# Weight buffers kept over the stages of a decoder layer, and deeper store buffers in its first fused stage

## The diff under test

The two weight buffers become one tensor that lives for the whole program, with two semaphores that count on over all stages. A stage that ends asks for the first chunks of the next one: the first fused stage and the front stage for two chunks of `w_out`, the output stages for one chunk of `w_q`. The front stage still loads its own chunks of `w_in` in halves, now into the shared tensor, and the stage of the experts uses that tensor as its second set of value rows. In the first fused stage the store buffers go from two to four, the turning of the weights of positions moves from the start to step 28 of 44 and the first mixing product that waits for it is that of the third head, and the loads of cached values of five samples are issued one chunk earlier. No arithmetic changes. The diff, without changes that only pass names on:

```diff
@@ -253,9 +253,7 @@
             for j in range(2):
-                col = Blocks().column(2 * j)
-                sp.dma_start(w[:, j], w_in[0].rearrange("(k p) n -> p k n", p=P)[:, :, col:col + CK])\
-                  .then_inc(w_ready[j], 16)
+                weights.load(sp, w_in, j, Blocks().column(2 * j))
@@ -374,6 +372,23 @@
+class Weights:
+    def __init__(self, ctx, nc):
+        self.w = ctx.enter_context(nc.sbuf_tensor("weights", [P, 2, KD, CK], F32))
+        self.ready = [nc.alloc_semaphore(f"weights_ready{j}") for j in range(2)]
+        self.view = lambda matrix: matrix[0].rearrange("(k p) n -> p k n", p=P)
+    def load(self, eng, matrix, c, col):
+        eng.dma_start(self.w[:, c % 2], self.view(matrix)[:, :, col:col + CK]).then_inc(self.ready[c % 2], 16)
+    def wait(self, eng, before, c):
+        eng.wait_ge(self.ready[c % 2], 16 * (before + c // 2 + 1))
 class TurnedProduct:
...
@@ -481,10 +496,13 @@
     LAST_PART = 2 * HALF
+    DEEP = 4
+    WEIGHTS_AT, HALF_UNITS = 28, 2
     UNIT_STEPS = (20, 21, 22, 23, 37, 38, 39, 40, 41, 42)
...
     PRODUCTS = 29
-    w_view = w_in[0].rearrange("(k p) n -> p k n", p=P)
+    w = weights.w
     with Stage(nc, name) as m:
@@ -493,7 +511,7 @@
         colT = m.sb("colT", [P, W])
-        kn, sn = m.sb("kn", [P, 2, CK]), m.sb("sn", [NS, 2, CK])
+        kn, sn = m.sb("kn", [P, DEEP, CK]), m.sb("sn", [NS, DEEP, CK])
         scores, probsT = m.sb("scores", [P, 2, KEYS]), m.sb("probsT", [P, KEYS])
...
@@ -572,23 +591,24 @@
                 sp.wait_ge(S["placed"], 2 * c + 2)
-                sp.dma_start(proj_d[SEQ:TOK, col:col + CK], sn[:, c % 2]).then_inc(stored_s[c % 2], 16)
+                sp.dma_start(proj_d[SEQ:TOK, col:col + CK], sn[:, c % DEEP]).then_inc(stored_s[c % DEEP], 16)
                 if kind == "k":
-                    sp.dma_start(proj_d[0:P, col:col + CK], kn[:, c % 2]).then_inc(stored_k[c % 2], 16)
+                    sp.dma_start(proj_d[0:P, col:col + CK], kn[:, c % DEEP]).then_inc(stored_k[c % DEEP], 16)
                 if kind == "v":
...
-                for j in range(2):
-                    sp.wait_ge(stored_s[j], 16 * ((c + 1 - j) // 2))
+                for j in range(DEEP):
+                    sp.wait_ge(stored_s[j], 16 * chunks_before(c, "qkv", j))
...
                 if c < STEPS // 2:
-                    sp.dma_start(w[:, c % 2], w_view[:, :, B.column(2 * c):B.column(2 * c) + CK])\
-                      .then_inc(w_ready[c % 2], 16)
+                    weights.load(sp, w_in, c, B.column(2 * c))
+                elif c < STEPS // 2 + 2:
+                    weights.load(sp, w_out, c, (c - STEPS // 2) * CK)
                 while next_part < PARTS and next_part - RING < parts_at(min(2 * c - 3, STEPS)).stop:
@@ -619,10 +639,11 @@
                           .then_inc(S["self_in"], 16)
-                if c == 21:
+                if c == 20:
                     sp.wait_ge(ada.part_used, PARTS)
...
                         load_value(b)
+                if c == 21:
                     sp.wait_ge(S["q_used"], NS)
...
@@ -679,9 +700,11 @@
         def _(act):
-            act.wait_ge(S["w_turned"], 1)
-            nc.scalar.copy(wT[:], psZ.rearrange("p (b k) -> p b k", b=GM_HEADS)).then_inc(S["w_set"], 1)
-            nc.scalar.copy(bT[:], psO[:, 0:GM_HEADS]).then_inc(S["w_set"], 1)
+            def keep_weights():
+                act.wait_ge(S["w_turned"], 1)
+                nc.scalar.copy(wT[:], psZ.rearrange("p (b k) -> p b k", b=GM_HEADS)).then_inc(S["w_set"], 1)
+                nc.scalar.copy(bT[:], psO[:, 0:GM_HEADS]).then_inc(S["w_set"], 1)
             act.wait_ge(S["zeroed"], 6)
@@ -740,6 +763,8 @@
                     position(at_step[s])
+                if s == WEIGHTS_AT + 1:
+                    keep_weights()
                 if 2 <= s < STEPS + 2 and B.kind(s - 2) == "g":
@@ -775,14 +800,14 @@
                 if kind in "qkv":
-                    after(dve, stored_s[a % 2], 16 * (a // 2))
+                    after(dve, stored_s[a % DEEP], 16 * chunks_before(a, "qkv", a % DEEP))
                     if kind == "k":
-                        after(dve, stored_k[a % 2], 16 * chunks_before(a, "k", a % 2))
-                        nc.vector.tensor_copy(kn[:, a % 2, half], psB[:, 0:P])
+                        after(dve, stored_k[a % DEEP], 16 * chunks_before(a, "k", a % DEEP))
+                        nc.vector.tensor_copy(kn[:, a % DEEP, half], psB[:, 0:P])
                     if kind == "v":
...
                         nc.vector.tensor_copy(v[:, col:col + P], psB[:, 0:P])
-                    nc.vector.tensor_copy(sn[:, a % 2, half], psB[0:NS, P:2 * P]).then_inc(S["placed"], 1)
+                    nc.vector.tensor_copy(sn[:, a % DEEP, half], psB[0:NS, P:2 * P]).then_inc(S["placed"], 1)
                     return
@@ -905,10 +930,13 @@
         def _(pe):
-            pe.wait_ge(S["w_masked"], 1)
-            for h in range(GM_HEADS):
-                nc.tensor.transpose(psZ[:, h * P:(h + 1) * P], wn[:, h], ident[:])
-            nc.tensor.transpose(psO[:, 0:GM_HEADS], bn[:], ident[0:GM_HEADS, 0:GM_HEADS]).then_inc(S["w_turned"], 1)
+            def turn_weights():
+                pe.wait_ge(S["w_masked"], 1)
+                pe.wait_ge(S["normalised"], HALF_UNITS)
+                for h in range(GM_HEADS):
+                    nc.tensor.transpose(psZ[:, h * P:(h + 1) * P], wn[:, h], ident[:])
+                nc.tensor.transpose(psO[:, 0:GM_HEADS], bn[:], ident[0:GM_HEADS, 0:GM_HEADS]).then_inc(S["w_turned"], 1)
@@ -930,7 +958,7 @@
                 pe.wait_ge(S["placed"], HALF * (h // 4 + 1))
-                if h == 0:
+                if h == HALF_UNITS:
                     pe.wait_ge(S["w_set"], 2)
@@ -957,7 +985,7 @@
                 if s % 2 == 0:
-                    pe.wait_ge(w_ready[c % 2], 16 * (c // 2) + 16)
+                    weights.wait(pe, 0, c)
                 after(pe, S["copied"], s - 1)
@@ -971,6 +999,8 @@
                         spatial(head_of(s - 4))
+                    if k == 4 and s == WEIGHTS_AT:
+                        turn_weights()
                     if k == 9 and s:
...
@@ -1234,6 +1264,9 @@
                                  [:, :, p * P:(p + 1) * P]).then_inc(fold_in[j], 16)
+            for c in range(2):
+                sp.wait_ge(S["block_done"], STEPS - 2 + 2 * c)
+                weights.load(sp, w_out, c, c * CK)
             n = 0
...
@@ -1665,12 +1696,17 @@
+            def chunk_used(c):
+                if product:
+                    product.wait_for(sp, product.full, c + 1)
+                else:
+                    sp.wait_ge(acc_full[c % 2], NTL * (c // 2 + 1))
             for c in range(CHUNKS):
-                if product:
-                    product.wait_for(sp, product.full, c - 1)
-                else:
-                    after(sp, acc_full[c % 2], NTL * (c // 2))
-                sp.dma_start(w[:, c % 2], w_view[:, :, c * CK:(c + 1) * CK]).then_inc(w_ready[c % 2], 16)
+                if c >= 2:
+                    chunk_used(c - 2)
+                    weights.load(sp, w_out, c, c * CK)
                 if ada:
@@ -1679,10 +1715,9 @@
                     load_mods(sp, mods_d, SC2, vec[SC2], mod_in[SC2])
-            if product:
-                product.wait_for(sp, product.full, CHUNKS)
-            for j in range(0 if product else 2):
-                sp.wait_ge(acc_full[j], NTL * CHUNKS // 2)
+            chunk_used(CHUNKS - 2)
+            weights.load(sp, w_q, 0, 0)
+            chunk_used(CHUNKS - 1)
             load_mods(sp, mods_d, SH2, vec[SH2], mod_in[SH2])
@@ -1803,7 +1838,7 @@
                 for j in range(2):
-                    pe.wait_ge(w_ready[j], 16 * i + 16)
+                    weights.wait(pe, before, 2 * i + j)
                     if product:
...
@@ -1962,7 +1996,8 @@
                     after(sp, acc_full[b], c - 1)
-                sp.dma_start(w[:, c % 2], w_view[:, :, c * CK:(c + 1) * CK]).then_inc(w_ready[c % 2], 16)
+                if c:
+                    weights.load(sp, w_q, c, c * CK)
                 if ada:
@@ -2096,7 +2131,8 @@
         scores, scores_s = m.sb("scores", [P, SEG, NKEYS]), m.sb("scores_s", [P, SEG, NKEYS])
-        v_more = m.sb("v_more", [P, R, D])
+        v_more = weights.w[:].rearrange("p j k n -> p (j k n)").rearrange("p (e d) -> p e d", e=R)
         diag = m.sb("diag", [P, VR, P])
@@ -2399,30 +2435,36 @@
-        w_ready = [nc.alloc_semaphore(f"first_w_ready{j}") for j in range(2)]
-        with nc.sbuf_tensor("hT0", [P, KD, width(FIRST)], F32) as hT, nc.sbuf_tensor("w0", [P, 2, KD, CK], F32) as w:
+        weights = Weights(ctx, nc)
+        pairs = [n // CK // 2 for n in (WIN, D, D)]
+        before_out1, before_route1 = pairs[0], pairs[0] + pairs[1]
+        before_out2 = before_route1 + pairs[2]
+        before_route2 = before_out2 + pairs[1]
+        with nc.sbuf_tensor("hT0", [P, KD, width(FIRST)], F32) as hT:
```

(54 more changed lines are left out.)

## The computation

```python
def decoder_layer(x, c, wl, bufs):
    sh1, sc1, gt1, sh2, sc2, gt2 = ada_mod(c, w_ada, b_ada)          # silu(c) @ w_ada + b_ada
    h = rms_norm(x, norm_g[0]) * (1 + sc1) + sh1
    mix, kv_rows, gv = token_mixers(h, w_in, gm_ln_g, gm_ln_b, w_s, b_s, bufs)
    x = x + gt1 * rms_norm(mix @ w_out, norm_g[1])
    h = rms_norm(x, norm_g[2]) * (1 + sc2) + sh2
    x = x + gt2 * rms_norm(peer(h, w_q, sub_keys, expert_u, expert_v), norm_g[3])
    return x, kv_rows, gv

def token_mixers(h, w_in, ...):
    proj = h @ w_in                          # 2048 x 5632: q, k, v, gu, gv
    ...                                      # 3 groups of 8 heads, windows (128,1), (512,4), (2048,16); samples also read a cache
    z = gmlp_spatial(gvn, w_s, b_s, ...)     # causal 128 x 128 weights of positions, one for each of 4 heads
    gm = gu * z
    return concat(att, gm), kv_rows, gvn

def peer(h, w_q, sub_keys, expert_u, expert_v):
    qr = h @ w_q                             # 8 heads; scores against 2 x 128 sub-keys
    ...                                      # top 16 of 128 x 128 experts for each head: 128 experts a token
    a = gelu(dot(h, expert_u[eidx]))
    return sum(gate * a * expert_v[eidx])
```

## The kernel as it stood

| | before |
|---|---|
| median of 3 runs | 3943.64 us (3943.22 to 3957.79) |
| the profiled execution | 3951.8 us |
| its span | 3949.9 us |
| TensorE busy | 3041.5 us (77%) |
| VectorE busy | 2118.7 us (54%) |
| DMA, mean over the span | 370 GB/s, 1462.56 MB |

### Profiler output for the unedited kernel

How to read it: one execution, slowest core, us unless ns; L and a number is a source line. 1 busy time by engine, 2 the same in 40 slices (tenths; PEclk the granted TensorE clock), 3 DMA queues, 4 the chain that set the end, 5 groups by cost and what they waited for, 6 DMA issues and landing times.

```text
span 3949.9 us, 34618 instructions
## 1 busy us (share of the span) xinstructions
PE 3041.5 (77%) x11614; PEld 1664.6 (42%) x11614; DVE 2118.7 (54%) x3304; ACT 883.0 (22%) x2189; POOL 1260.6 (32%) x1120
## 2 busy tenths in 40 slices
PE   4697667788999877498877777777777777777776
PEld 2676556545565566455332322232323232322221
DVE  1114230677765654564655555566666665555543
ACT  1012111212443410211322222222222232222212
POOL 0100000334443232143444334334444433434442
PEclk8898878989999988799999999999999999999998
DMA  9899779799998798698999999999999999999997
GB/s 388 285 341 325 243 254 370 284 385 367 328 354 307 275 335 319 241 355 334 391 422 422 422 422 422 422 422 422 422 422 422 422 422 421 422 422 422 422 422 314
DMA packets 406787, 1462.56 MB, mean 370 GB/s; under 512 B 43753, under 2 KB 231025, under 8 KB 266385
## 3 DMA queue, kind: packets, MB, share of 16 engines
q0 software_dynamic: 151312, 1092.12, 67.1%
q1 hardware_dynamic: 229130, 354.70, 25.5%
q10 hardware_dynamic: 26224, 14.18, 1.2%
HBM read 1427.19 MB, written 38.52 MB: 371 GB/s over the span
## 4 chain that ended last, share of the span: by engine, by line
issue 25%; POOL 14%; DMA 13%; DVE 1%; ACT 0%; POOLq 0%; PE 0%; SPq 0%; DVEq 0%; ACTq 0%; PEldq 0%
DMA slots_u<-in_expert_u_dram,experts 11%; POOL slots_u L2171 6%; POOL exp_v_more L2172 4%; POOL slots_v L2172 3%; DMA slots_u<-in_expert_u_dram,exp_experts_s 1%; DVE slots_u L1052 0%; DMA exp_gain_s<-mods_d 0%; DVE exp_y L2193 0%; POOLq L2167 0%; DVE exp_y L2194 0%; PE exp_acc L2369 0%; ACT exp_acc L2271 0%; ACT exp_y L2270 0%; ACT L2273 0%; DVE exp_onehot L1883 0%
## 5 line engine op out<-in xcount | busy, mean ns | idle before, releaser
L2321 PE MATMUL exp_acc<-slots_v,exp_diag 128*128 128x512 f32 x1600 | 754.7, 617 | 256.9 <-ACT exp_diag L2261 245.0
L2321 PE MATMUL exp_acc<-exp_v_more,exp_diag 128*128 128x512 f32 x1568 | 749.3, 628 | 220.6 <-ACT exp_diag L2261 220.0
L1052 DVE CUSTOM_DVE_ANT_0 slots_u<-slots_u,exp_h_odd 128x2048 f32<-128x2048 f32 x256 | 586.8, 2292 | 536.8 <-DMA slots_u<-in_expert_u_dram,experts 534.2
L2171 POOL DMA_INDIRECT slots_u<-in_expert_u_dram,experts x392 | 384.6, 981 | 1048.6 <-DVE slots_dots L1052 960.5
L1052 DVE CUSTOM_DVE_ANT_0 slots_u<-slots_u,slots_h 128x2048 f32<-128x2048 f32 x256 | 584.6, 2289 | 245.9 <-DMA slots_u<-in_expert_u_dram,experts 206.9
L2321 PEld LDWEIGHTS exp_acc<-slots_v,exp_diag 128*128 128x128 f32 x1600 | 296.1, 194 | 715.5 <-ACT exp_diag L2261 400.8
L2321 PEld LDWEIGHTS exp_acc<-exp_v_more,exp_diag 128*128 128x128 f32 x1568 | 298.7, 198 | 669.7 <-issue 454.3
L1597 PE MATMUL front_low<-front_hT,front_w 128*128 128x384 f32 x1408 | 494.7, 502 | 34.0 <-DMA front_w<-in_w_in_dram 22.6
L1058 ACT ACTIVATE slots_gelu<-slots_dots 128x1 f32<-128x1 f32 x520 | 105.5, 203 | 1630.9 <-DVE slots_dots L1052 1622.4
L1039 POOL DMA_INDIRECT slots_u<-in_expert_u_dram,experts x120 | 224.7, 1873 | 671.7 <-DVE hT L1072 652.7
L1072 DVE SCALAR_TENSOR_TENSOR hT<-slots_v,slots_weight,hT 128x2048 f32<-128x2048 f32 x116 | 272.0, 2344 | 203.3 <-ACT slots_weight L1065 202.3
(11 more groups left out here) (382 smaller groups left out, 2344.0 us busy)
## 6 DMA issues: line engine op xcount, KB each, us to landing
w<-in_w_in_dram SPq DMA_DIRECT2D x22, 2048.0 KB, 11.2
front_w<-in_w_in_dram SPq DMA_DIRECT2D x44, 1024.0 KB, 16.3
ada_ada_w<-in_w_ada_dram SPq DMA_DIRECT2D x16, 2048.0 KB, 23.2
first_ada_w<-in_w_ada_dram SPq DMA_DIRECT2D x16, 2048.0 KB, 14.6
out_w<-in_w_out_dram SPq DMA_DIRECT2D x16, 2048.0 KB, 21.1
route_w<-in_w_q_dram SPq DMA_DIRECT2D x16, 2048.0 KB, 18.7
out_ada_w<-in_w_ada_dram SPq DMA_DIRECT2D x8, 2048.0 KB, 19.7
route_ada_w<-in_w_ada_dram SPq DMA_DIRECT2D x8, 2048.0 KB, 17.9
```

The costliest lines, as they stand in the source:

```text
L1052: self.nc.vector.tensor_tensor_reduce(u, u, h2, 1.0, 0.0, ALU.mult, ALU.add, self.dots[:, e:e + 1])\
L2171: pool.indirect_dma_start(slots.u[:, j], None, slots.U, at).then_inc(slots.u_in[j], 16)
L2321: last = nc.tensor.matmul(acc[:, c * N:(c + 1) * N], lhsT, rows[:, c * N:(c + 1) * N], **flags)
```

## On the chip

Run time went down by 0.63%.

With the change the kernel takes 3926.9 us in the median of 8 runs (3917.4 to 3934.5), against 3952.4 us (3937.8 to 3963.2) for the kernel before in 8 runs: a ratio of 0.9937, 95% interval 0.9922 to 0.9952. That is 0.0063 x 3952.4 = 25 us less. The profiled execution took 3934.4 us, with a span of 3932.5 us; it is one of the two longest of the eight, so the two traces are 17.4 us apart and the medians 25 us.

A forecast was written before the change was run, and what follows sets the result against it. Behind 1800 us the experts' gathers fill the DMA engines, so gains lie only ahead, where transfers idle at the joints between stages. 11 + 5 + 10 + 5 + 7 + 4 = 42 us gave 3902 us, between 3878 and 3925.

The forecast's parts named there:

- An early start of the first fused stage is worth 11 us, not the whole wait of 23.8 us: Start of first fused stage: products start at once on two present chunks, but VectorE's wait for GpSimd's masks binds; about 11 us.
- Four store buffers win 5 us: First fused stage: TensorE waits 21.9 us for store buffers, but DMA is at 0.96; deep buffers win back about 5 us.
- First output stage 10 us, first routing stage 5 us: Early chunks: two moved into the tail before the output stage, 12 us, 10 counted; one for routing, 5.7 us, 5 counted.
- The second output stage wins 7 us: Second output stage: two chunks come earlier; of TensorE's longest wait for weights, 16.5 us, 7 us are counted as won.
- Its price is a deduction from these 7 us, for loads that are issued ahead of copies the front stage must finish: Front stage's end: early loads are issued ahead of stores it must finish, so only 7 of the 16.5 us are counted.
- The second routing stage wins 4 us: Second routing stage: one chunk loaded early wins 4 us.
- The tails lose 12 us each and the stages behind win nothing: First fused and front stages' tails: small transfers queue behind early loads, 12 us lost at each; about 3965 us; slower 0.03.

## Review

### Why the gain was real and smaller than predicted

**Main cause.** The kernel gained 25 us (ratio 0.9937, interval 0.9922 to 0.9952) at two places. First, the first fused stage starts on weight chunks that already lie in memory, where before TensorE waited 23.8 us for GpSimd: the stage went from 337.4 to 327.2 us, and with the weights of positions turned at its start again it took 339.6 us and the ratio was 0.9960 (0.9944 to 0.9976). Second, three chunks of 2.1 MB came early, ahead of the first output and the first routing stage: these went from 145.6 to 137.8 and from 124.7 to 118.8 us. With only these chunks loaded as before the ratio was 0.9989 (0.9973 to 1.0005), nothing left that can be told from the kernel before: the first fused stage still took 327.4 us there, but the end of the front stage was as long as with the whole change.

The gain fell short of the 42 us that were predicted above all where the front stage hands over to the second output stage: 7 us were counted as won there, and between the two traces 6.9 us were lost. Of the 24.6 us by which these traces miss the sum (42 - 17.4), 13.9 lie at this handover, 5.8 in the first fused stage (16 counted, 10.2 won), 4.1 in the second routing stage and 2.2 in the first output stage; the rest of the kernel gives 1.4 back.

Step by step:

- *An early start of the first fused stage is worth 11 us, not the whole wait of 23.8 us.* Right in size. The third chunk was asked for 17.4 us into the stage, after 27.2 us, and the stage won 10.2 us in all. What stopped the products was not quite the step that was named: not the masks that VectorE waits for (121.30 us), but ahead of them ScalarE's first copy, which waits for GpSimd's constants until 119.21 us. Both come out of the same sequence on GpSimd, 2 us apart, so the size held all the same.
- *Four store buffers win 5 us.* Too high by the stage's length: with two buffers put back it took 330.0 us, against 327.2 to 329.4 us in four traces with four buffers, so 0.6 to 2.8 us. The waits for the buffers rose from 16.8 to 22.5 us and those for weights fell from 20.1 to 15.3 us: most of what the buffers freed came back as waits for transfers, which were at 0.99 over 274 us of this stage. The kernel's time decides nothing here (ratio 0.9951, 0.9930 to 0.9972). The earlier loads of cached values, the third part of the change in this stage, were not tried alone.
- *First output stage 10 us, first routing stage 5 us.* Nearly right: 7.8 and 5.9 us. Both are held by transfers (358 and 366 GB/s before); at these rates the three chunks are 12 and 5.7 us by estimate, of which 13.7 us came off. Two of them moved into the tail of the first fused stage, where DMA rose from 0.20 to 0.37 of the time and that stage lost nothing by it, and one into the end of the first output stage, where DMA rose from 0.41 to 0.55.
- *The second output stage wins 7 us.* This step failed, in the wait that it drew on and in the price. The 7 us were taken from TensorE's longest wait for weights in that stage, 16.5 us. But this wait stood ahead of the fourth chunk, which can be asked for only when the second buffer is free again and then lands beside the gathers (403 GB/s in that stretch); for the two chunks that now come early TensorE had waited 2.8 us. So the stage won 3.3 us, and its longest wait stayed, at 16.7 us.
- *Its price is a deduction from these 7 us, for loads that are issued ahead of copies the front stage must finish.* The price was larger than the gain: the tail of the front stage, from behind its last load of attention operands, took 46.7 us, and 38.0 us with these two loads taken out; the last stores were issued at the same time in both, and the next stage began 8.5 us later. The 35.6 us of the first trace of the kernel before are no fair base, as TensorE kept its full clock there; with the clock at half, as in the other traces, the kernel before took 38.2 us. In that tail DMA was full already, 1.04 in the first 26 us of the kernel before. Without the early loads the next stage began 3.2 us after ScalarE had issued its last stores (1358.83 with 1.06 us to issue, to 1363.05); with them 11.6 us after, while DMA was still busy and all engines idle. Order in the queue explains 3 us of it: with the copies put ahead of the loads the tail was 43.6 us. The rest goes with the 4.2 MB themselves, with which the front stage's last transfers share the engines: at the 365 GB/s of that stretch they are 11.5 us by estimate. From 1360.0 to 1370.5 us ScalarE's queue, with the last stores, moved 1249 packets (0.61 MB), and beside it SyncE's queue 1195 packets (2.35 MB); without the loads only ScalarE's queue moved anything from 1360 us to the end of the stage. The Trainium skill says, on the page "DMA: Bandwidth & Descriptors", section "Queues, rings and completion order", that each DMA engine turns from one queue to another after every packet. This trace agrees, as far as nearly equal numbers of packets of both queues can show it.
- *And the output stage behind it?* It took 251.8 to 273.8 us in five traces with early chunks and 276.9 to 279.2 us in three without, and its length follows TensorE's wait for weights: 10.8 us at 251.8 us, 20.3 at 263.3, 32.9 at 273.6 and 35.7 at 279.2. The early chunks explain 2.8 us of this wait. Why this wait is 22 us shorter in one trace than in another with the same code for this stage stays open; the shortest is of the fastest of ten runs of its kernel, and no kernel with early chunks was profiled twice. With these loads taken out, the kernel took 3918.4 us (ratio 0.9928, 0.9906 to 0.9949): whether the handover as a whole costs or gives a little is open, a gain from it isn't shown, and 7 us are at the edge of what the two intervals allow.
- *The second routing stage wins 4 us.* Not between the two traces, 205.6 and 205.7 us: TensorE's wait of 6.7 us for the first chunk is gone, but its waits for later chunks rose from 2.3 to 6.1 us. Over all traces the stage took 195.6 to 206.0 us with the early chunk and 205.6 and 209.5 us without; what belongs to the chunk there and what to the run wasn't separated.
- *The tails lose 12 us each and the stages behind win nothing* was named as the strongest way to end slower (two times 12 us on 3943.6 us are 3968 us, not the 3965 us named). It happened in part at one of the two tails, the front stage's (8.5 us), and not at the other.

The median of 3926.9 us lies 1.9 us above the range that was given, whose centre was counted from 3943.6 us, the median of three runs; in the longer series the kernel before took 3952.4 us. Counted from there, the 42 us would have given 3910 us and the measured time would have lain inside a range as wide, so the last 1.9 us are bad luck with the base, and the 17 us between 42 and 25 are not.

### What to carry to other kernels

A prefetch over a stage's end pays when DMA idles in the tail it is moved into and the stage behind is held by transfers; both are read from the DMA share, tail by tail: at 0.20 and 0.41 three early chunks took 13.7 us off the stages behind, at 1.04 two of them lengthened the tail by 8.5 us. Ask of a long wait for weights which chunk it stands ahead of: the 16.5 us here were the fourth chunk's, and the two that moved had 2.8 us. When a wait at a stage's start is removed, find the next engine that waits on the same producer: of 23.8 us, 10 were there to be had. When a change has several parts, compare stage lengths over several traces, because a stage that swings by 22 us between traces with the same code for it hides a part worth 5.

### What the runs showed of the hardware that was not expected

At the start of the front stage's tail TensorE waited 2.2 us for a copy of ScalarE, in each of the eight traces. Behind this wait its granted clock fell from full (2.4 GHz) to half (1.2 GHz) for some 25 us in seven of them, though the trace shows it busy throughout, and stayed full in the eighth. From the last load of operands to the last store issued the tail then took 35 us, not 28 us, but only 2.6 us of that reached the end of the stage. The second output stage, with the same instructions, took 251.8 to 273.8 us, and the difference is TensorE's wait for weights: 10.8 us in the shortest and 33.3 us in the longest.
